# A norm's scale fused into one VectorE operation, and block scatters issued by the sync engine

**Trace summary.** One profiled execution on the slowest core, in us unless ns is written; L12 is line 12 of the kernel. 1 busy time (PEld: TensorE's weight loads), 2 busy tenths in 40 slices (PEclk: granted clock), 3 DMA queues, 4 the chain that ended last, 5 costly groups with the idle time before them and its releaser, 6 DMA issues.

```text
span 2189.4 us, 45377 instructions
## 1 busy us (share of the span) xinstructions
PE 1988.8 (91%) x19408; PEld 1800.5 (82%) x19408; DVE 1246.6 (57%) x2123; ACT 953.9 (44%) x1882; POOL 4.9 (0%) x30
## 2 busy tenths in 40 slices
PE   5999989989999896899989998989999999779997
PEld 4899968878888776689989997888889778668996
DVE  3554355656445574677556645455654565758853
ACT  4334464344456433433454445443444754343343
POOL 0000000000000000000000000000000000000000
PEclk8999999999999898899999999898999999889998
DMA  7776745556565456697646655443554436267762
GB/s 253 225 222 197 215 139 153 154 145 170 136 172 137 128 145 144 159 260 226 192 121 183 180 172 137 138 121 93 132 137 111 131 104 167 71 152 224 227 191 91
DMA packets 579798, 353.37 MB, mean 161 GB/s; under 512 B 43988, under 2 KB 539638, under 8 KB 578046
## 3 DMA queue, kind: packets, MB, share of 16 engines
q1 hardware_dynamic: 490634, 302.74, 49.0%
q10 hardware_dynamic: 88964, 47.74, 8.8%
HBM read 332.27 MB, written 18.50 MB: 160 GB/s over the span
## 4 chain that ended last, share of the span: by engine, by line
PE 71%; DVE 10%; DMA 8%; ACT 6%; issue 3%; ACTq 2%; SPq 0%; DVEq 0%
PE bank L881 69%; DMA ring<-in_w_ada 3%; DMA ring<-in_ffn_up 2%; DVE far L1932 2%; DVE ring_r L733 2%; DMA far<-in_state_gdn_ssm 1%; ACT w_hi_r L725 1%; DVE big L1932 1%; PE bank L646 1%; PE bank L659 1%; ACTq L572 1%; ACTq L627 1%; DVE far L1935 1%; DMA lt_blocks<-far 1%; DVE y L1932 1%
## 5 line engine op out<-in xcount | busy, mean ns | idle before, releaser
L881 PE MATMUL bank<-big_r,w_hi_r 128*128 128x264 f32 x4160 | 1083.1, 295 | 55.8 <-DVE h_r L1932 40.8
L881 PE MATMUL bank<-big_r,ring_r 128*128 128x264 f32 (+1 forms) x3456 | 1000.8, 290 | 0.0
L881 PEld LDWEIGHTS bank<-big_r,w_hi_r 128*128 128x128 f32 x4160 | 755.9, 193 | 128.0 <-issue 93.4
L881 PE MATMUL bank<-h_r,w_hi_r 128*128 128x264 f32 x2752 | 803.3, 292 | 0.0
L733 DVE TENSOR_TENSOR ring_r<-ring,w_hi_r 128x1024 fp32r<-128x1024 f32 (+2 forms) x440 | 524.5, 1195 | 473.1 <-ACT w_hi_r L725 469.4
L881 PEld LDWEIGHTS bank<-big_r,ring_r 128*128 128x128 f32 (+1 forms) x3456 | 669.8, 194 | 1.0
L725 ACT CAST w_hi_r<-ring 128x1024 fp32r<-128x1024 f32 (+2 forms) x440 | 452.6, 1029 | 500.3 <-PE bank L881 287.0
L881 PEld LDWEIGHTS bank<-h_r,w_hi_r 128*128 128x128 f32 x2752 | 536.8, 195 | 1.1
L881 PE MATMUL bank<-big,far 64*64 64x64 f32 (+2 forms) x1440 | 153.1, 267 | 0.0
L881 PEld LDWEIGHTS bank<-big,far 64*64 64x64 f32 (+1 forms) x1440 | 118.7, 144 | 7.2 <-issue 6.7
L881 PE MATMUL bank<-ring,c 128*32 128x256 f32 x1152 | 94.0, 402 | 30.2 <-DMA ring<-in_w_ada 22.2
(11 more groups left out here) (283 smaller groups left out, 1885.4 us busy)
## 6 DMA issues: line engine op xcount, KB each, us to landing
ring<-in_ffn_up SPq DMA_DIRECT2D x176, 512.0 KB, 4.8
ring<-in_w_in SPq DMA_DIRECT2D x148, 512.0 KB, 3.9
ring<-in_w_ada SPq DMA_DIRECT2D x144, 512.0 KB, 4.0
ring<-in_ffn_down SPq DMA_DIRECT2D x64, 512.0 KB, 4.4
far<-in_state_gdn_ssm ACTq DMA_DIRECT2D x28, 512.0 KB, 5.7
ring<-in_ffn_down SPq DMA_DIRECT2D x32, 384.0 KB, 3.5
ring<-in_w_out SPq DMA_DIRECT2D x16, 512.0 KB, 4.6
out_sample_gdn_ssm<-far ACTq DMA_DIRECT2D x16, 512.0 KB, 4.6
```

The source lines that it names most:

```text
L881: return pe.matmul(out, lhsT, rhs, start=start, stop=stop)
```

**Old kernel.**

| what | before |
|---|---|
| median of 3 runs | 2193.46 us (2188.81 to 2196.22) |
| profiled execution, time / span | 2191.18 / 2189.4 us |
| TensorE, VectorE, ScalarE busy | 1988.8 (91%), 1246.6 (57%), 953.9 us (44%) |
| mean granted TensorE clock | 0.945 |
| chain that ended last | PE 71%, VectorE 10%, DMA 8%, ScalarE 6%, issue 3%, ScalarE's queue 2% |
| TensorE waiting for the low half at an entrance (bank <- VectorE h_r) | 40.8 us, 8 times |
| scalar_tensor_tensor, 128 x 256 (rs <- big, pcol, rs) | 485 ns, mean of 78 |
| issue of a scatter transfer by ScalarE (far <- t_blocks) | 48 times, median 470 ns; 4.0 us to landing |
| issue of a weight load by the sync engine | mostly 370 ns; 3.9 to 4.8 us to landing |

**Reference program.**

```python
def sub_in(t, i):
    return rmsnorm(t, norm_pre[i]) * (1.0 + m_scale[:, i, None]) + m_shift[:, i, None]

x = sub_out(x, swiglu(sub_in(x, 0), ffn_up[0], ffn_down[0]), 0, FFN_RES)
h = sub_in(x, 1)
pa, pb, pg = split_cols(h @ w_in, [A_COLS, B_COLS, 2 * D_MODEL])
ya, shift_new, wkv_new = rwkv7_branch(pa, ...)          # a scan over time, done in chunks by the kernel
yb, conv_new, ssm_new = gdn_branch(pb, ...)             # a chunked delta rule with triangular inverses
x = sub_out(x, (g_a * ya + g_b * yb) @ w_out, 1, 1.0)
x = sub_out(x, swiglu(sub_in(x, 2), ffn_up[1], ffn_down[1]), 2, FFN_RES)
```

**Change tried.** At a sublayer's entrance VectorE now forms x * scale * factor in one operation per tile (`scaled_x`), ScalarE adds the shift and writes the rounded high half in one operation, and VectorE adds the shift again and subtracts the high half. The eight sample columns are handled by VectorE alone, in a few small operations between the first two tiles. The first entrance of the first layer is no longer a special case (`first_scales` is gone). In the mixing, the scatter of all three lots moves from ScalarE's instruction stream to the sync engine's. There it stands ahead of the first weight load that waits for the tile before the scatter's turn or a later one.

```diff
-        def scatter(act, run):
-            act.wait_ge(inv_z.sem, inv_z.at(run + 1))
-            act.wait_ge(block_out.sem, block_out.at(9 * run + 1))
+        def scatter(sp, m, run):
+            sp.wait_ge(inv_z.sem, inv_z.nth(3 * m + run + 1))
+            sp.wait_ge(block_out.sem, block_out.nth(27 * m + 9 * run + 1))
             into = inv_sets[run][1].rearrange("p u t w -> p u (t w)")
             for rows, cols, part_of in blocks():
-                act.dma_start(into[rows, ...], t_blocks[part_of]...).then_inc(block_out.sem, block_out.one())
+                sp.dma_start(into[rows, ...], t_blocks[part_of]...).then_inc(block_out.sem, block_out.step)
...
+                scatters = [(m, run) for m in range(DEPTH) for run in range(3)]
                 for n in sorted(range(len(plan)), key=lambda n: before[n]):
...
+                    if scatters and before[n] >= where[(scatters[0][0], *TILES[SCATTER0[scatters[0][1]] - 1])]:
+                        sp.wait_ge(lin_done.sem, done((scatters[0][0], *TILES[SCATTER0[scatters[0][1]] - 1])))
+                        scatter(sp, *scatters.pop(0))
...
                     load(n)
...
                     def enter(sub, hi):
-                        for j in range(NT + 1):
-                            if j < NT:
-                                if l or sub:
-                                    act.wait_ge(scaled.sem, scaled.next(act))
-                                elif j == 0:
-                                    act.wait_ge(scaled.sem, scaled.next(act, NT))
-                                act.activation(h[:, j, 0:NPR], h[:, j, 0:NPR], ACT.Identity, bias=modv[:, 3 * NT * sub + j, 0:1],
-                                               scale=mod_a[:, NT * sub + j, 0:1]).then_inc(act_chain.sem, act_chain.one())
-                                affine = act_chain.all()
-                            if j:
-                                act.wait_ge(act_chain.sem, before_it)
-                                act.copy(hi[:, j - 1, :], h[:, j - 1, :]).then_inc(cut_ready.sem, cut_ready.one())
-                            before_it = affine
+                        for j in range(NT):
+                            act.wait_ge(scaled.sem, scaled.next(act))
+                            act.activation(hi[:, j, 0:NPR], h[:, j, 0:NPR], ACT.Identity,
+                                           bias=modv[:, 3 * NT * sub + j, 0:1]).then_inc(cut_ready.sem, cut_ready.one())
...
-                                scatter(act, run)
+                                for _ in blocks():
+                                    block_out.one()
...
                     def sub_in(s, hi):
-                        begun = l == 0 and s == 0
-                        hs, shift = h[:, :, NPR:T], modv[:, 3 * NT * s:3 * NT * s + NT, 1:NROW]
-                        if not begun:
-                            dve.wait_ge(rs_ready.sem, rs_ready.next(dve))
-                            tt(hs, xT[:, :, NPR:T], bm(rs[:, NPR:T], NT)).then_inc(dve_chain.sem, dve_chain.one())
+                        rows, bias = y[:, :, NPR:T], modv[:, 3 * NT * s:3 * NT * s + NT, :]
+
+                        def scaled_x(j):
+                            stt(h[:, j, 0:NPR], xT[:, j, 0:NPR], mod_a[:, NT * s + j, 0:1], rs[:, 0:NPR],
+                                ALU.mult, ALU.mult).then_inc(scaled.sem, scaled.one())
+
+                        dve.wait_ge(x_ready.sem, x_ready.all())
+                        tt(rows, xT[:, :, NPR:T], mod_a[:, NT * s:NT * (s + 1), 1:NROW]).then_inc(dve_chain.sem, dve_chain.one())
+                        dve.wait_ge(dve_chain.sem, dve_chain.all())
                         dve.wait_ge(rs_ready.sem, rs_ready.next(dve))
-                        ...
-                        for j in range(NT + BEHIND):
-                            if j < (1 if begun else NT):
-                                scaled_x(j)
-                            if j >= BEHIND:
-                                n = j - BEHIND
-                                dve.wait_ge(cut_ready.sem, cut_ready.next(dve))
-                                tt(h_lo[:, n, :], h[:, n, :], hi[:, n, :].bitcast(F32), ALU.subtract).then_inc(h_ready.sem, h_ready.one())
+                        scaled_x(0)
+                        tt(rows, rows, bm(rs[:, NPR:T], NT)).then_inc(dve_chain.sem, dve_chain.one())
+                        scaled_x(1)
                         dve.wait_ge(dve_chain.sem, dve_chain.all())
+                        tt(rows, rows, bias[:, :, 1:NROW], ALU.add).then_inc(dve_chain.sem, dve_chain.one())
+                        dve.wait_ge(dve_chain.sem, dve_chain.all())
+                        dve.tensor_copy(hi[:, :, NPR:T], rows).then_inc(dve_chain.sem, dve_chain.one())
+                        dve.wait_ge(dve_chain.sem, dve_chain.all())
+                        tt(h_lo[:, :, NPR:T], rows, hi[:, :, NPR:T].bitcast(F32), ALU.subtract)
+                        for j in range(NT):
+                            dve.wait_ge(cut_ready.sem, cut_ready.next(dve))
+                            stt(h_lo[:, j, 0:NPR], h[:, j, 0:NPR], bias[:, j, 0:1], hi[:, j, 0:NPR].bitcast(F32),
+                                ALU.add, ALU.subtract).then_inc(h_ready.sem, h_ready.one())
+                            if j + 2 < NT:
+                                scaled_x(j + 2)
```

More of the change, by code:

```diff
@@ L41 @@
 FFN_RES = 0.5
-BEHIND, GATE_AT = 3, 16
+GATE_AT = 16
 RMS_EPS, L2A_EPS, L2B_EPS, GN_EPS = 1e-6, 1e-12, 1e-6, 6.4e-4
@@ L619, in clear @@
             i.then_inc(inv_z.sem, inv_z.one())
-        def scatter(act, run):
-            act.wait_ge(inv_z.sem, inv_z.at(run + 1))
-            act.wait_ge(block_out.sem, block_out.at(9 * run + 1))
+        def scatter(sp, m, run):
+            sp.wait_ge(inv_z.sem, inv_z.nth(3 * m + run + 1))
+            sp.wait_ge(block_out.sem, block_out.nth(27 * m + 9 * run + 1))
             into = inv_sets[run][1].rearrange("p u t w -> p u (t w)")
             for rows, cols, part_of in blocks():
-                act.dma_start(into[rows, :, 2 * cols.start:2 * cols.stop], t_blocks[part_of].rearrange("u s t w -> s u (t w)")).then_inc(block_out.sem, block_out.one())
+                sp.dma_start(into[rows, :, 2 * cols.start:2 * cols.stop],
+                             t_blocks[part_of].rearrange("u s t w -> s u (t w)")).then_inc(block_out.sem, block_out.step)
         def invert(pe, run, s):
@@ L1967, in gate_of @@
                         dve.wait_ge(dve_chain.sem, dve_chain.all())
-                    def scaled_x(j):
-                        tt(h[:, j, 0:NPR], xT[:, j, 0:NPR], rs[:, 0:NPR]).then_inc(scaled.sem, scaled.one())
-                    def first_scales():
-                        dve.wait_ge(rs_ready.sem, rs_ready.next(dve))
-                        tt(h[:, :, NPR:T], xT[:, :, NPR:T], bm(rs[:, NPR:T], NT)).then_inc(dve_chain.sem, dve_chain.one())
-                        for j in range(1, NT):
-                            scaled_x(j)
@@ L1978, in sub_in @@
-                    def sub_in(s, hi):
-                        begun = l == 0 and s == 0
-                        hs, shift = h[:, :, NPR:T], modv[:, 3 * NT * s:3 * NT * s + NT, 1:NROW]
-                        if not begun:
-                            dve.wait_ge(rs_ready.sem, rs_ready.next(dve))
-                            tt(hs, xT[:, :, NPR:T], bm(rs[:, NPR:T], NT)).then_inc(dve_chain.sem, dve_chain.one())
-                        dve.wait_ge(dve_chain.sem, dve_chain.all())
-                        for b, op in ((mod_a[:, NT * s:NT * (s + 1), 1:NROW], ALU.mult), (shift, ALU.add)):
-                            tt(hs, hs, b, op).then_inc(dve_chain.sem, dve_chain.one())
-                            dve.wait_ge(dve_chain.sem, dve_chain.all())
-                        for j in range(NT + BEHIND):
-                            if j < (1 if begun else NT):
-                                scaled_x(j)
-                            if j >= BEHIND:
-                                n = j - BEHIND
-                                dve.wait_ge(cut_ready.sem, cut_ready.next(dve))
-                                tt(h_lo[:, n, :], h[:, n, :], hi[:, n, :].bitcast(F32), ALU.subtract).then_inc(h_ready.sem, h_ready.one())
@@ new lines, in sub_in @@
+                    def sub_in(s, hi):
+                        rows, bias = y[:, :, NPR:T], modv[:, 3 * NT * s:3 * NT * s + NT, :]
[5 more added lines that the diff above has]
+                        dve.wait_ge(dve_chain.sem, dve_chain.all())
+                        dve.wait_ge(rs_ready.sem, rs_ready.next(dve))
+                        scaled_x(0)
+                        tt(rows, rows, bm(rs[:, NPR:T], NT)).then_inc(dve_chain.sem, dve_chain.one())
+                        scaled_x(1)
+                        dve.wait_ge(dve_chain.sem, dve_chain.all())
+                        tt(rows, rows, bias[:, :, 1:NROW], ALU.add).then_inc(dve_chain.sem, dve_chain.one())
[9 more added lines that the diff above has]
+                                scaled_x(j + 2)
@@ L2050, in _ @@
```

(1 more changed line is left out.)

**Outcome.** Run time stayed within half a per cent, up by 0.31%.

The change made the kernel a little slower: 2199.06 us (median of 21 runs, 2191.73 to 2208.46) against 2193.46 us (21 runs, 2184.89 to 2203.35). The ratio is 1.0031, 95% interval 1.0018 to 1.0044, about 7 us. The profiled execution took 2196.19 us (span 2194.5 us, mean granted TensorE clock 0.941).

What follows compares the result with a forecast made beforehand. The prediction took TensorE to bound the kernel (91% busy), with the change touching stretches where it waits for ScalarE and VectorE. Gains of 4 + 6 + 4 less 3 made 11 us, giving 2182 us, range 2168 to 2199.

Steps and rivals of the forecast that it cites:

- The norm at the entrances: At six sublayer entrances, the first matmul comes about 2.6 us after the factor instead of 3.3: 0.7 us each, 4 us.
- ScalarE rid of 48 issues and of the waits ahead of them: In the mixing, ScalarE sheds 48 issues of 0.47 us: 6 us gained for lot three, 4 us for the other four lots.
- Held weight loads: In the mixing, weight loads on the sync engine may go out after the scatter's eight issues: 3 us charged in all.
- The forecast's own counter-case: Sync engine waits for the third store, holds weights over 12 us; ring runs dry, 5 us six times: 2210 us; slower 0.13.

**Why the prediction was wrong.**

The main cause of the measured outcome: the scatter (eight transfers that bring the inverted blocks back, in each of three lots per layer) stands in the sync engine's order ahead of weight loads and waits there for ScalarE's clearing of the target or for the store of the inverses, and the weight loads behind it wait as well. With the same norm and the same scatters issued by the idle GpSimd the kernel took 2176.31 us (0.9929 of before); on the sync engine it took 2199.06 us (1.0031). The place costs about 22 us, and that is more than everything the change gains.

- **The norm at the entrances, forecast 4 us (0.7 us at each of six).** This held, a little low. At an entrance the first matmul comes 2.18 us after VectorE's first operation with the norm's factor instead of 3.30; the forecast said 2.6, though the operations that it listed add up to 2.42. TensorE's waits for the low halves of its input fell from 40.8 to 35.0 us, about 1 us at five entrances and 0.5 at the first. With the norm alone the kernel took 2187.8 us, 0.9978 [0.9954, 1.0001] of before: about 5 us, though the interval reaches 1.
- **ScalarE rid of 48 issues and of the waits ahead of them, forecast 10 us (6 for lot three, 4 for the others).** The size of the sum was right: from the norm alone to the norm with the scatter on GpSimd it is 0.49%, about 11 us; its split over the lots was not measured. It was had where the waiting engine held nobody else.
- **Held weight loads, forecast 3 us.** This step failed. It was priced as if a load only went out behind the eight issues, 4 to 5 us. But the sync engine waits first. In the third lot of layer 1 the last load ahead of the scatter went out at 1785.47 and the next at 1806.08, a gap of 20.6 us of which the issues were 4.85, where before the change the same loads were 3.1 us apart; the other five lots have gaps of 11.7 to 23.1 us. ScalarE then stood 7.12 us before a conversion whose tile had not landed, and TensorE ran dry for 3.9 us and came back at a granted clock of 0.61 instead of 1.00. Over the run ScalarE's conversions waited 36.9 us instead of 6.8 for the weights of the mixing. What was priced at 3 us measured 22.
- **The forecast's own counter-case**, that the sync engine waits for the store of the third lot and holds the weights over 12 us, was the mechanism that came about, and loads were held in every lot. It was given a time of 2210 us, from 30 us of cost, and a slower kernel a chance of 0.13; the cost measured 22. The trace of before had the evidence: ScalarE's scatter began at 1805.82, when the store issued at 1803.63 had landed, and 12.6 us after the sync engine had issued a weight load at 1793.22. On the sync engine, that load had to stand behind the scatter.

With the measured terms the sum is -5 - 11 + 22 = +6 us. That it comes out near the change's +7 us is no check of its own: each term is the difference of two neighbouring kernels on the way from before to after.

That it is the wait, and not only the eight issues and their traffic on the weights' queue, two runs show. With ScalarE issuing the scatters and the sync engine only waiting at the same places, the kernel took 2199.56 us (1.0032 of before), 12 us more than without the wait; its trace does not show where these 12 us lie. With the sync engine issuing the same scatters two tiles later it took 2187.93 us (0.9964), by the ratios 15 us less than the change, and the gap in the third lot of layer 1 fell from 20.6 to 7.05 us. What makes up the remaining 8 us to the GpSimd version stays open.

The Trainium skill, "DMA: Bandwidth & Descriptors", section "Issuing engines are not separate DMA queues", says that starting transfers from several engines at once saves only the sequencer's time for issuing them, usually small beside the transfer itself. Here the issues took 3.8 to 4.9 us per lot on the sync engine, 24.7 us in all six, which is no less than the 22 us that the sync engine's place cost; but this time alone does not account for them, since the wait without any issue cost 12 us and the same issues two tiles later gave 15 us back.

With the scatter alone on the sync engine and the norm as before, the kernel took 2214.49 us (1.0104 [1.0068, 1.0139]), some 23 us more than before, where the parts would give 11; this is not explained. Its profiled execution, itself 6 us above that median, lost some 6 us in a stretch ahead of the first scatter, at a granted clock of 0.87 instead of 1.00, and single executions of kernels with the same work differ by 5 us up to there.

**What to carry to other kernels.**

Before a transfer is moved to another engine's stream, look at what stands behind it there and at when its conditions come true: an engine that issues in order pays a wait with everything behind it. A prefetcher that runs ahead of the compute is a bad place for a transfer that waits on the compute's late results; an engine with nothing else to do, or a place two tiles later in the same order, took 22 and 15 us off here. And an issue time that was spared is only a gain if what the spared engine does next has its data: here ScalarE soon waited 7.12 us for one of the very loads that had been held.

**What the runs showed of the hardware.**

In one place a short idle time of TensorE cost more than itself: 3.9 us without work were followed by 8.6 us at a mean granted clock of 0.61, and the same 64 small matmuls took 3.63 us in it that took 2.06 us at 1.00 in the kernel before. GpSimd issued these transfers at about the pace of the sync engine, eight in 4.4 to 4.6 us against 3.8 to 4.9. A transfer of the scatter landed 3.9 us after its issue by GpSimd and 2.0 us after its issue by the sync engine (medians); there no weight load went out alongside.
